# Row norms: the reciprocal root as a power on GpSimd, VectorE's small steps interleaved, and a second buffer for one set of norm weights

**Trace summary.** The page is one execution under the profiler, slowest core; times in us unless marked ns, Lnnn a source line. Parts: engine busy times, 40 slices in busy tenths (PEclk is TensorE's granted clock), DMA queues, the critical chain, the costliest instruction groups (busy, mean ns, idle before and its releaser), DMA issues.

```text
span 1765.5 us, 30619 instructions; the slowest of 8 cores (1743.8 to 1765.5 us)
## 1 busy us (share of the span) xinstructions
PE 1537.5 (87%) x9341; PEld 807.4 (46%) x9341; DVE 1035.2 (59%) x2100; ACT 873.6 (49%) x2145; POOL 94.3 (5%) x188
## 2 busy tenths in 40 slices
PE   4769777899999886699999789999898866899997
PEld 2435454344444432244444346665445422566643
DVE  7846775766644224866644677774433467667644
ACT  2555246755523235765531366663242368666521
POOL 2300010000000000000000000000000000000000
PEclk9979878999999987899999899999998978999999
DMA  9430125477810672076743347679127720577271
GB/s 159 74 55 1 38 52 150 84 120 117 123 25 1 141 170 55 10 148 111 133 116 108 114 87 119 115 127 27 7 69 175 153 68 1 113 130 122 36 45 61
DMA packets 57703, 157.09 MB, mean 89 GB/s; under 512 B 23355, under 2 KB 23611, under 8 KB 47977
## 3 DMA queue, kind: packets, MB, share of 16 engines
q0 software_dynamic: 17888, 93.89, 33.1%
q1 hardware_dynamic: 39657, 61.26, 15.6%
HBM read 231.43 MB, written 18.07 MB: 141 GB/s over the span
## 4 chain that ended last, share of the span: by engine, by line
PE 64%; DVE 12%; DMA 8%; issue 7%; ACT 6%; SPq 3%; DVEq 0%; POOL 0%; ACTq 0%; POOLq 0%
PE bank L957 17%; PE bank L962 16%; PE bank L983 16%; DMA arena<-gsd 3%; PE bank L1189 3%; PE bank L1163 2%; DVE arena L820 2%; PE bank L910 2%; PE bank L1168 2%; DMA gsd<-arena 1%; SPq L1084 1%; DMA cfs<-arena 1%; PE bank L1683 1%; DVE arena L795 1%; DMA arena<-c 1%
## 5 line engine op out<-in xcount | busy, mean ns | idle before, releaser
L957 PE MATMUL bank<-arena 128*128 128x512 bf16 (+2 forms) x1760 | 344.3, 339 | 8.8 <-DVE arena L1052 5.0
L962 PE MATMUL bank<-arena 128*128 128x512 bf16 (+2 forms) x1760 | 343.3, 338 | 0.8 <-DVE arena L1052 0.8
L983 PE MATMUL bank<-arena 128*128 128x512 bf16 (+1 forms) x1496 | 327.4, 380 | 0.0
L1060 DVE SCALAR_TENSOR_TENSOR arena<-arena 128x512 f32<-128x512 f32 (+2 forms) x220 | 141.8, 645 | 180.8 <-ACT arena L1023 179.4
L957 PEld LDWEIGHTS bank<-arena 128*128 128x128 bf16 x1760 | 171.2, 98 | 143.0 <-issue 10.5
L962 PEld LDWEIGHTS bank<-arena 128*128 128x128 bf16 x1760 | 172.2, 98 | 136.5 <-issue 2.2
L983 PEld LDWEIGHTS bank<-arena 128*128 128x128 bf16 (+1 forms) x1496 | 145.4, 98 | 174.3 <-issue 1.8
L1018 ACT COPY arena<-bank 128x512 f32<-128x512 f32 (+2 forms) x220 | 110.4, 502 | 217.8 <-PE bank L957 215.9
L795 DVE SCALAR_TENSOR_TENSOR arena<-arena,bank 128x512 f32<-128x512 f32 (+1 forms) x136 | 91.0, 685 | 176.0 <-PE bank L983 165.7
L783 ACT ACTIVATE bank<-arena 128x512 f32<-128x512 f32 (+1 forms) x136 | 81.3, 598 | 159.6 <-DVE arena L816 106.0
L1023 ACT ACTIVATE arena<-bank,arena 128x512 f32<-128x512 f32 (+2 forms) x220 | 155.0, 705 | 0.0
(11 more groups left out here) (254 smaller groups left out, 1730.4 us busy)
## 6 DMA issues: line engine op xcount, KB each, us to landing
arena<-w_gu POOLq DMA_DIRECT2D x44, 1024.0 KB, 10.5
arena<-w_dn POOLq DMA_DIRECT2D x44, 512.0 KB, 13.2
arena<-gsd SPq DMA_DIRECT2D x48, 263.0 KB, 9.4
arena<-lngb SPq DMA_DIRECT2D x8, 1024.0 KB, 7.5
arena<-xp SPq DMA_DIRECT2D x16, 512.0 KB, 7.5
arena<-w_inc POOLq DMA_DIRECT2D x8, 1024.0 KB, 11.0
yp<-arena SPq DMA_DIRECT2D x16, 512.0 KB, 2.9
gsd<-arena SPq DMA_DIRECT2D x16, 263.5 KB, 10.4
```

The source lines that it names most:

```text
L957: ins = pe.matmul(gb[:, :n], sv[:, k, j * 128:(j + 1) * 128], XB[:, k, c0:c0 + n], start=k == 0, stop=k == 7)
L962: ins = pe.matmul(ub[:, :n], sv[:, k, 256 + j * 128:256 + (j + 1) * 128], XB[:, k, c0:c0 + n], start=k == 0, stop=k == 7)
L983: ins = pe.matmul(bk, HID[:, k, c:c + n], WDN[:, k, h * 512:(h + 1) * 512], start=k == 0, stop=k == NH - 1)
L1060: dve.scalar_tensor_tensor(aa[:, :p], g[:, 1:1 + p], colP(fcw + NH + hj), aa[:, :p], ALU.mult, ALU.add).then_inc(*S.tap1(st, l, r))
```

**Old kernel.**

| what | value |
|---|---|
| median of three runs | 1767.83 us |
| the profiled execution | 1767.07 us, span of the slowest core 1765.5 us |
| spans of the eight cores | 1743.8 to 1765.5 us |
| granted TensorE clock, mean by core | 0.937 to 0.944 |
| TensorE matmuls busy | 1537.5 us (87%) |
| VectorE busy | 1035.2 us (59%) |
| ScalarE busy | 873.6 us (49%) |
| GpSimd busy | 94.3 us (5%) |
| the chain that ended last | PE 64%, DVE 12%, DMA 8%, issue 7%, ACT 6% |
| line 777, the root (ACT) | 68 of them; 140.4 us of ScalarE idle before, most until DVE line 810 |
| line 823, the bias step (DVE) | 68 of 1283 ns; 13.1 us of idle before, until line 820 |

**Task.**

```python
def _layer_norm(x, g, b):
    mu = jnp.mean(xf, axis=-1, keepdims=True)
    xc = xf - mu
    var = jnp.mean(xc * xc, axis=-1, keepdims=True)
    y = xc * lax.rsqrt(var + LN_EPS) * g + b

def _conv_ffn(x, cache, w_gate, w_up, conv_w, conv_b, w_down):
    gate, new_cache = _causal_dwconv(x @ w_gate, cache, conv_w, conv_b)
    return (jax.nn.silu(gate) * (x @ w_up)) @ w_down, new_cache

for l in range(2):
    # l = 0: state-space and gated mixer; l = 1: GLU, depthwise conv, norm, silu, @ w_out_c
    mp = mixer(xp)
    xp = _layer_norm(ALPHA * xp + mp, ln_mix_g[l], ln_mix_b[l])
    hp = _conv_ffn(xp, ...)
    xp = _layer_norm(ALPHA * xp + hp, ln_ffn_g[l], ln_ffn_b[l])
```

**Patch.** The reciprocal root becomes one power of -0.5 on GpSimd, so ScalarE's square root and VectorE's reciprocal go. The variance is formed from sums scaled differently. VectorE's small steps of row i-1 and row i are placed between its long ones. GpSimd's program is reordered: the powers of the mix rows stand between the loads of FFN unit 0 and unit 1, so unit 1's load is issued after the power of the last row but one, and unit 2's after that of the last row. The norm weights of half two's first norm get a buffer of their own and are loaded once the last FFN products of half one are done. (Lines kept out are marked "...".)

```diff
@@ -82,15 +82,15 @@
     "pe_setup": ("bmm", "km"),
     "vnorm": ("v_bn", "v_mv", "v_eps", "v_rstd", "v_off", "v_norm", "v_g", "vn", "gbias0", "gbias", "gtok0", "gtok"),
     "s5_vec": ("md", "wad", "scan", "dm", "fs1", "fs2", "fs"),
-    "s5_pool": ("p_first", "zl", "pc"),
+    "pool_ops": ("half", "rrs", "p_first", "zl", "pc"),
     "pe_sample": ("rowsum", "usm", "s0t", "xss", "yss", "yts", "zms", "sntm", "gtok_tr", "fst_tr", "swap"),
     "act_sample": ("us", "s0b", "ye_s", "gl_s", "gbf_s", "sg_s", "snt", "gss", "fst"),
     "vec_sample": ("sns0", "tq", "sns", "ya_s"),
     "ln_vec": ("rb", "ln_m2", "ln_var", "ln_eps", "ln_sub", "hat"),
     "ln_act": ("sq", "ln_log", "ln_rs"),
     "ln_pe": ("st_m", "st_e"),
-    "row_vec": ("res", "rmean", "rmsq", "rmv", "reps", "rrs", "rgain", "aff"),
-    "row_act": ("rsq", "rsd", "xbt", "xb"),
+    "row_vec": ("res", "rsums", "rmean", "rmv", "rpos", "reps", "rgain", "aff"),
+    "row_act": ("rsq", "xbt", "xb"),
     "row_pe": ("proj", "xtr"),
 }
 SHARED_BY = {event: sem for sem, events in SHARED.items() for event in events}
@@ -479,11 +479,15 @@
     HID = F_.take([128, NH, NCOL], BF16)
     GRR = [F_.take([128, 2 + 512]) for _ in range(3)]
     AA = [F_.take([128, 512]) for _ in range(2)]
+    SG_W = F_.w
     SG = [F_.take([128, 512]) for _ in range(2)]
     CF = F_.take([128, NH, NS * 2])
     NEWG = F_.take([128, NH, NS])
+    CFP_W = F_.w
     CFP = F_.take([128, NH, 2])
     WDN = F_.take([128, NH, 1024], BF16)
+    GBT1 = view(SG_W, [128, 2, 1024])
+    assert SG_W + 2048 <= CFP_W
 
 
     XROWS = [view(STG_W + 6144 + 1024 * i, [128, 1024]) for i in range(8)]
@@ -771,56 +775,68 @@
             act.copy(XB[:, 4 * h:4 * h + 4, c:c + n], bank(("xtr", tag, h))[:, 0:4 * n].rearrange("p (a b) -> p a b", a=4)
                      ).then_inc(*S.xb(tag, h))
 
-    def act_root(act, tag, i, n):
-        bn = RBN[i % 2]
-        act.wait_ge(*S.reps[tag])
-        act.activation(bn[:n, 15:16], bn[:n, 14:15], AF.Sqrt, scale=-1.0).then_inc(*S.rsd(tag))
-
     def act_row_sq(act, tag, i, n):
         bn = RBN[i % 2]
         for h in range(2):
             act.wait_ge(*S.res[tag, h])
-            act.activation(bank(("p", tag, h))[:n, :], X32R[i][:n, 512 * h:512 * h + 512], AF.Square, scale=1.0 / 32.0,
+            act.activation(bank(("p", tag, h))[:n, :], X32R[i][:n, 512 * h:512 * h + 512], AF.Square, scale=32.0,
                            accum_out=bn[:n, 2 + h:3 + h]).then_inc(*S.rsq(tag, h))
 
-    def dve_row_stats(dve, tag, i, n, src, wait_x):
+    def gain_of(tag):
+        return GBT0 if tag[:3] == (0, "mix", 0) else GBT1 if tag[:3] == (1, "mix", 0) else GBT
+
+    def dve_row_res(dve, tag, i, n, h, src, wait_x):
         bn = RBN[i % 2]
         x = X32R[i]
-        if i >= 2:
-            dve.wait_ge(*S.aff[tag[:3] + (i - 2,)])
-        wait_x(i)
-        for h in range(2):
-            f = slice(512 * h, 512 * h + 512)
-            dve.wait_ge(*S.proj[tag, h])
-            dve.scalar_tensor_tensor(x[:n, f], src(i)[:n, f], ALPHA, bank(("p", tag, h))[:n, :], ALU.mult, ALU.add,
-                                     accum_out=bn[:n, h:h + 1]).then_inc(*S.res(tag, h))
+        f = slice(512 * h, 512 * h + 512)
+        if h == 0:
+            if i >= 2:
+                dve.wait_ge(*S.aff[tag[:3] + (i - 2,)])
+            wait_x(i)
+        dve.wait_ge(*S.proj[tag, h])
+        dve.scalar_tensor_tensor(x[:n, f], src(i)[:n, f], ALPHA, bank(("p", tag, h))[:n, :], ALU.mult, ALU.add,
+                                 accum_out=bn[:n, h:h + 1]).then_inc(*S.res(tag, h))
+
+    def pool_row(pool, tag, i, n):
+        bn = RBN[i % 2]
+        pool.wait_ge(*S.reps[tag])
+        pool.tensor_tensor(bn[:n, 16:17], bn[:n, 14:15], SGN[:n, 4:5], ALU.pow).then_inc(*S.rrs(tag))
+
+    def dve_row_sums(dve, tag, i, n):
+        bn = RBN[i % 2]
+        dve.wait_ge(*S.res[tag, 1])
+        dve.wait_ge(*S.rsq[tag, 1])
+        dve.tensor_tensor(bn[:n, 4:6], bn[:n, 0:3:2], bn[:n, 1:4:2], ALU.add).then_inc(*S.rsums(tag))
 
     def dve_row_var(dve, tag, i, n):
         bn = RBN[i % 2]
-        dve.wait_ge(*S.res[tag, 1])
-        dve.tensor_scalar(bn[:n, 12:13], bn[:n, 0:1], bn[:n, 1:2], 1.0 / 1024.0, ALU.add, ALU.mult
-                          ).then_inc(*S.rmean(tag))
-        dve.wait_ge(*S.rmean[tag])
-        dve.wait_ge(*S.rsq[tag, 1])
-        dve.tensor_scalar(bn[:n, 4:5], bn[:n, 2:3], bn[:n, 3:4], None, ALU.add).then_inc(*S.rmsq(tag))
-        dve.wait_ge(*S.rmsq[tag])
-        dve.scalar_tensor_tensor(bn[:n, 13:14], bn[:n, 12:13], bn[:n, 12:13], bn[:n, 4:5], ALU.mult, ALU.subtract
+        dve.wait_ge(*S.rsums[tag])
+        dve.scalar_tensor_tensor(bn[:n, 13:14], bn[:n, 4:5], bn[:n, 4:5], bn[:n, 5:6], ALU.mult, ALU.subtract
                                  ).then_inc(*S.rmv(tag))
+        dve.tensor_scalar(bn[:n, 12:13], bn[:n, 4:5], 1.0 / 1024.0, None, ALU.mult).then_inc(*S.rmean(tag))
         dve.wait_ge(*S.rmv[tag])
-        dve.tensor_scalar(bn[:n, 14:15], bn[:n, 13:14], 0.0, LN_EPS, ALU.min, ALU.subtract).then_inc(*S.reps(tag))
-
-    def dve_row_norm(dve, tag, i, n):
+        dve.tensor_scalar(bn[:n, 13:14], bn[:n, 13:14], -2.0 ** -20, 0.0, ALU.mult, ALU.max).then_inc(*S.rpos(tag))
+
+    def dve_row_eps(dve, tag, i, n):
+        bn = RBN[i % 2]
+        dve.wait_ge(*S.rpos[tag])
+        dve.tensor_scalar(bn[:n, 14:15], bn[:n, 13:14], LN_EPS, None, ALU.add).then_inc(*S.reps(tag))
+
+    def dve_row_gain(dve, tag, i, n):
         bn = RBN[i % 2]
         x = X32R[i][:n, :]
-        dve.wait_ge(*S.rsd[tag])
-        dve.reciprocal(bn[:n, 16:17], bn[:n, 15:16]).then_inc(*S.rrs(tag))
         if i == 0:
             dve.wait_ge(*S.gbt[tag[:3]])
-        gbt = GBT0 if tag[:3] == (0, "mix", 0) else GBT
-        dve.scalar_tensor_tensor(x, x, bn[:n, 12:13], gbt[:n, 0, :], ALU.subtract, ALU.mult).then_inc(*S.rgain(tag))
+        dve.wait_ge(*S.rmean[tag])
+        dve.scalar_tensor_tensor(x, x, bn[:n, 12:13], gain_of(tag)[:n, 0, :], ALU.subtract, ALU.mult
+                                 ).then_inc(*S.rgain(tag))
+
+    def dve_row_bias(dve, tag, i, n):
+        bn = RBN[i % 2]
+        x = X32R[i][:n, :]
         dve.wait_ge(*S.rgain[tag])
         dve.wait_ge(*S.rrs[tag])
-        dve.scalar_tensor_tensor(x, x, bn[:n, 16:17], gbt[:n, 1, :], ALU.mult, ALU.add).then_inc(*S.aff(tag))
+        dve.scalar_tensor_tensor(x, x, bn[:n, 16:17], gain_of(tag)[:n, 1, :], ALU.mult, ALU.add).then_inc(*S.aff(tag))
 
 
 
@@ -864,13 +880,21 @@
         for tag, i, c, n in tags:
             if between:
                 between(i)
-            dve_row_stats(dve, tag, i, n, src, wait_x)
+            dve_row_res(dve, tag, i, n, 0, src, wait_x)
             if i >= 1:
                 t2, i2, _, n2 = tags[i - 1]
-                dve_row_norm(dve, t2, i2, n2)
+                dve_row_eps(dve, t2, i2, n2)
+            dve_row_res(dve, tag, i, n, 1, src, wait_x)
+            if i >= 1:
+                dve_row_gain(dve, t2, i2, n2)
+            dve_row_sums(dve, tag, i, n)
+            if i >= 1:
+                dve_row_bias(dve, t2, i2, n2)
             dve_row_var(dve, tag, i, n)
         tag, i, c, n = tags[-1]
-        dve_row_norm(dve, tag, i, n)
+        dve_row_eps(dve, tag, i, n)
+        dve_row_gain(dve, tag, i, n)
+        dve_row_bias(dve, tag, i, n)
 
     def act_project(act, st, which, l, before=None):
         tags = row_tags(st, which, l)
@@ -879,7 +903,6 @@
             if before:
                 before(i)
             act_row_sq(act, tag, i, n)
-            act_root(act, tag, i, n)
             if turned and i >= 1:
                 t2, i2, c2, n2 = tags[i - 1]
                 act_cast(act, t2, i2, n2)
@@ -934,14 +957,28 @@
         pool.dma_start(out=WDN[:, 2 * b:2 * b + 2, :].rearrange("p a b -> p (a b)"), in_=D["w_dn"][l, b]
                        ).then_inc(*S["wdn%d" % b].dma(st, l))
 
+    def pool_gu(pool, st, l, un):
+        pool_w(pool, ("gu", st, l, un), D["w_gu"][l, un], ("up_mm", (st, l, un * 2 + 1, tiles_of(st)[-1][2])))
+
+    def pool_mix_rows(pool, st, l):
+        tags = row_tags(st, "mix", l)
+        pool_gu(pool, st, l, 0)
+        for tag, i, c, n in tags[:-1]:
+            pool_row(pool, tag, i, n)
+        pool_gu(pool, st, l, 1)
+        tag, i, c, n = tags[-1]
+        pool_row(pool, tag, i, n)
+
     def pool_ffn(pool, st, l):
-        lt = tiles_of(st)[-1][2]
-        for un in range(11):
-            pool_w(pool, ("gu", st, l, un), D["w_gu"][l, un], ("up_mm", (st, l, un * 2 + 1, lt)))
-            if un >= 2:
-                pool_down(pool, st, l, un - 2)
+        for un in range(2, 11):
+            pool_gu(pool, st, l, un)
+            pool_down(pool, st, l, un - 2)
         for b in range(9, 11):
             pool_down(pool, st, l, b)
+
+    def pool_ffn_rows(pool, st, l):
+        for tag, i, c, n in row_tags(st, "ffn", l):
+            pool_row(pool, tag, i, n)
 
     def pe_ffn(pe, st, l):
         for r, (hj, c0, n, ti) in enumerate(ffn_items(st)):
```

(31 more changed lines are left out.)

**After the run.** Faster: a run takes 1.1% less time than it did.

The changed kernel takes 1749.93 us (median of four runs, 1745.51 to 1946.14) against 1768.38 us of the kernel before in the same comparison. The ratio is 0.9887 with a 95% interval of 0.9865 to 0.9908, so it is 1.1% faster, some 20 us. The run of 1946.14 us had one die at a granted clock of 0.80; it stands in that median, but not in the ratio, and the median of the other three is 1748.55 us. The spans of the eight cores in the profiled execution are 1726.1 to 1747.0 us, at a mean clock of 0.937 to 0.944, which is the clock of before.

The account below looks back on a forecast made before the run. VectorE's and ScalarE's norm steps were taken to set the pace in the mix stages, TensorE in the down projections. The terms -10 -12 -4.5 -2 +6 gave about -22 us, so 1746 us, range 1735 to 1759 us.

Parts of the forecast that it names:

- Nine mix rows with Silu between them: Mix rows with Silu: about half of two 1.28 us table changes comes off, 1.3 us a row, 12 us in all.
- each row without Silu: 25 mix rows without Silu: waits between small steps, reciprocal and root's round trip go, some 0.4 us each, 10 us.
- The pace of a row: Mix rows: what is left is a loop of bias, cast, turn, two squares and sums, about 5 us.
- The weights at the change of halves: Change of halves: the gain step's wait of 4.47 us for its norm weights goes, 4.5 us saved.
- The FFN starts: All four FFN starts: unit 1's load, issued 2 to 3 us later, stalls TensorE; 1.5 us each, 6 us lost.
- The last row's tail and the first Silu of each FFN give 2 us: Tail of the last row and first Silu of each FFN: together 2 us saved.
- The strongest way to be slower: GpSimd power over 4 us: 34 mix rows wait some 2 us more, about 1800 us; slower by over 0.2%: chance 0.05.

**Why the prediction was right, and where it was off.**

The forecast was 1746 us, 22 us faster; measured are 1749.93 us and 18.5 us (20 us by the ratio). The way and nearly the size were right, but several terms were wrong and partly cancelled, so that the sum came so near is in part luck.

**The main cause.** The change is faster because the root is off ScalarE. With the root moved to GpSimd, but VectorE's old order and the shared weight buffer, the kernel was 0.72% (12.7 us) faster, although this already pays for a late end of 5.4 us. In that kernel the stages of layer 1's mixer projection were 13.9 us shorter. With only the table changes removed, by a scaling in place of the square root in the kernel before, ScalarE's loads fell from 50 to 25 on each core, these two stages got 8.5 us shorter, the FFN starts 4.5 us, and the kernel 1.0%. So the table changes are the largest single part. The other 5.4 of the 13.9 us are a difference of two kernels: they go by the round trip through ScalarE, the reciprocal and the sums taken together, which no run separates. The new order on VectorE with the root left on ScalarE gave 0.27%, and made layer 1's mix stages 4.0 us longer.

**Nine mix rows with Silu between them.** It was forecast that half of two table changes of 1.28 us would come off each row, 12 us in all, beside 0.4 us for each row without Silu. The two stages got 4.9 and 11.4 us shorter, 16.3 us against some 15 from both terms together. The sum was right, its parts were not: with only the table changes removed the stages were 8.5 us shorter where 12 were counted, so the round trip, the small steps and the order together gave more than was counted for them. The cost of one change can be read in the kernel before, core 3:

```profile
1456.24 1.28 ACT L777 ACT_TABLE_LOAD   x1 [1.55 <-DVE arena L810]
1457.54 0.20 ACT L777 ACTIVATE arena<-arena 128x1 f32<-128x1 f32 x1
...
1458.79 1.28 ACT L1218 ACT_TABLE_LOAD   x1
1460.09 1.31 ACT L1218 ACTIVATE arena<-arena 128x384 bf16<-128x384 f32 x2
```

The root and the Silu each start 1.30 us after their load does. The Trainium skill, page "ScalarE: Activation LUTs", section "What ACT_TABLE_LOAD costs", gives about 1283 ns for a load, and the trace agrees (1283 ns, all of them). The page adds a drain that brings a switch to 2.66 us; here the next function starts 1.30 us after the load does, so the shorter figure holds.

**The pace of a row.** A loop of bias, cast, turn, two squares and sums of about 5 us was forecast, against 5.2 to 5.6 before. From the third row on, most rows of layer 0, and those of layer 1 without Silu, now stand 5.00 us apart. Layer 0's two mix stages got 3.5 us and, beside the weights' 3.8 us, 4.4 us shorter, 0.46 us for each of their 17 rows. The loop can be read on core 3:

```profile
735.23 1.28 DVE L839 SCALAR_TENSOR_TENSOR arena<-arena 128x1024 f32<-128x1024 f32 x1
...
736.60 1.14 ACT L770 CAST arena<-arena 128x512 bf16<-128x512 f32 x2 [1.66 <-DVE arena L839]
...
737.64 1.06 ACT L775 CAST arena<-bank 128x512 bf16<-128x512 f32 x2
...
738.60 0.62 ACT L782 ACTIVATE bank<-arena 128x512 f32<-128x512 f32 x1
...
739.22 0.60 ACT L782 ACTIVATE bank<-arena 128x512 f32<-128x512 f32 x1
...
740.04 0.16 DVE L809 TENSOR_TENSOR arena<-arena 128x2 f32<-128x2 f32 x1 [0.48 <-ACT bank L782]
740.23 1.28 DVE L839 SCALAR_TENSOR_TENSOR arena<-arena 128x1024 f32<-128x1024 f32 x1
```

The bias step (line 839) releases the cast of its row (770), then come the turn of the row before (775), the squares of the next row (782), the sums (809), and the next bias step 5.00 us after the first. ScalarE works for some 3.2 us of it (736.60 to 739.82), and VectorE's residual and gain steps fit in beside that. This step was right.

**The weights at the change of halves.** Forecast was that a wait of 4.5 us goes; the own buffer put into the kernel before took 3.8 us off the stage (54.8 to 51.0). This step was right.

**The FFN starts.** Forecast was a stall at all four, of 1.5 us each after TensorE had got part of it back, 6 us. The mechanism was right: the load of unit 1 sits behind the power of the last row but one. Its size was not. On core 3 TensorE waited 1.61, 3.20, 5.10 and 5.09 us for it, and behind a gap it ran for a while at a granted clock of 0.57. With the load issued ahead of that power the four stages were 12.3 us shorter, so a start costs 3.1 us on average, though that kernel's whole time isn't shorter beyond the noise. The up stages grew by only 7.1 us, because the missing table change at the first Silu gave some 4.5 us back there; that is what they lost with the table changes alone removed.

**The end of the kernel.** The step that failed is "The last row's tail and the first Silu of each FFN give 2 us". The Silu gave more than that, 4.5 us, and the tail does not give time, it costs 5.0 us. The end comes 5.6 us later behind VectorE's last step, so up to there the stage got some 0.6 us shorter. But GpSimd's last power ends only 1.4 us before VectorE's last step does, and the closing drain of GpSimd's program, 10.51 us long, ends last. The program ended 7.85 us behind VectorE's last step instead of 2.28 us, on every core; with the last stage's roots put back on ScalarE it was 2.3 us again.

**The sum.** The mix stages gave 28.0 us where 26.5 were counted. The FFN stalls (12.3 where 6 was counted) less the first Silu (4.5) would be 7.8 us; the up stages grew by 7.1. The end is +5.0, and for it and the Silu together -2 was counted. -28.0 +7.1 +5.0 is -15.9 us; 1.9 us more came off stages that the change does not touch, which gives the 17.8 us by which the mean span of the cores fell (1754.1 to 1736.2).

**The strongest way to be slower,** a power of over 4 us, did not come: the powers took 0.55 us in the median and 2.07 at most, and VectorE waited for them 4.2 us in all on core 3.

**What to carry to other kernels.**

A small function on ScalarE that needs a table of its own costs two table changes wherever it stands between users of another table; replacing it by a scaling for one run measures that cost before anything is moved (the values are then wrong, the times hold). Here that run was 1.0% faster, where the whole change brought 1.1%. When work moves to the engine that also issues loads in order, go through every load that now stands behind a computed result, at stage starts above all (TensorE's wait for them rose from 2.0 to 15.0 us), and let no compute be that engine's last work before the end of the program. A new order can be worth nothing, or cost, until the thing that made the old one necessary is gone: the sums in front of the bias step help only once ScalarE reaches the squares early.

**What the runs showed of the hardware.**

GpSimd's power of 128x1 or 16x1 values takes 0.55 us, but 1.50 us when VectorE's gain step over two SBUF tensors starts just ahead of it, in all 64 such cases on the eight cores. At the end of the changed kernel, core 3:

```profile
1731.25 1.27 DVE L831 SCALAR_TENSOR_TENSOR arena<-arena 16x1024 f32<-16x1024 f32 x1
1731.43 1.50 POOL L803 TENSOR_TENSOR arena<-arena 16x1 f32<-16x1 f32 x1 [7.42 <-DVE arena L823]
1733.04 1.27 DVE L839 SCALAR_TENSOR_TENSOR arena<-arena 16x1024 f32<-16x1024 f32 x1 [0.51 <-POOL arena L803]
```

There VectorE waits 0.51 us for it. The Trainium skill, page "GPSIMD Engine Reference", section "Specifications", says that the two engines share their SBUF interfaces and contend when VectorE's instruction has two SBUF inputs; the trace agrees, and beside the residual step, which reads one operand from PSUM, 211 of 227 powers took 0.55 us. The other 16 took 2.07 us: there the gain step began 0.39 us after the power, and in the 211 it began 0.36 to 0.38 us after it. Why so small a difference decides is open.

GpSimd's drain at the end of its program took 10.51 us behind a power (the same in the kernel with the power alone) and 19 to 22 us behind weight loads, where it was hidden.
